# Two trunk layers on one chip: projection tiles reordered around the convolution, fewer pooling products, loads at the phase boundary moved

## The edit

- Stage A2: in every block the values come first; in the last two blocks V and GB of both stand joined ahead of all 16 QM tiles. Convolution groups begin after the 19th tile of A2, four in every five tiles. The layer norm's statistics are taken in two halves (LH while the convolution runs, LW after it). LT goes only among the last two blocks.
- Bias heads: five (NET) are made in A2; heads 5 to 7 are loaded into space of their own at the end of A2 and made during prompts' attention.
- Loads: keys of all eight prompt tiles go ahead of the queries; the cached keys wait for the first gates, and the first layer-1 modulation weights wait for prompt tile 2; the second residual tile no longer waits for the first to land. The base of the gates (bg) is loaded after the values of the fourth block. Cached values, gate and modulation weights and the band table are laid out by the host so that each row of a load is contiguous (`values_with_ones`, `column_blocks`).
- Pooling: the window product of one channel tile takes 6 matmuls for prompts and 7 or 8 for samples, in place of 8 and 11 or 12.

```diff
+NET = 5
+
...
 def order_a2():
+    items = [("UWL",)]
+    for i, s in enumerate(A2[:-2]):
+        nt = len(STA[s][1])
+        items += [("V", s, 0)] + [("GB", s, c) for c in range(4)] + [("QM", s, 0)]
+        for k in range(1, nt):
+            items += [("V", s, k), ("QM", s, k)]
+        items += [("QM", s, k) for k in range(nt, 8)]
+        if STA[s][0] == 0:
+            items += [("KT", s, jj) for jj in range(nt)]
+    for s in A2[-2:]:
+        for c in range(4):
+            items += [("V", s, c), ("GB", s, c)]
+    items += [("QM", s, k) for s in A2[-2:] for k in range(8)]
     out = []
...
+    g = m = et = slot = cvs = 0
+    lh, lw, lx = [("LH", w) for w in range(33)], [("LW", w) for w in range(33)], [("LX", w) for w in range(33)]
     lr, lt = [("LR",)], [("LT", grp, c) for grp in range(7) for c in range(4)]
...
+    after = []
+    for n, item in enumerate(items):
+        kind = item[0]
+        out.append(item)
+        if kind == "UWL":
+            continue
+        s = item[1]
+        i, nt = POS[s], len(STA[s][1])
+        out += after
+        after = []
+        if kind == "QM":
+            after = [("QB", s, item[2])] + ([("SQ", s, item[2] // 4)] if item[2] % 4 == 3 else [])
+        if (i < 5 and item == ("V", s, nt - 1)) or (i >= 5 and item == ("GB", s, 3)):
+            out.append(("SV", s))
+            if i == 3:
+                out.append(("BGL",))
+        slot += 1
+        late = i >= 5 and kind == "QM"
+        if slot > 19 and g < NGRP:
+            cvs += 1
+            if cvs % 5 != 0:
                 out.append(("CV", g))
                 g += 1
...
+        if kind != "KT" and g >= 19 and lh:
+            k = 2 if kind == "GB" or g == NGRP else 1
+            out += lh[0:k]
+            del lh[0:k]
+        elif kind != "KT" and g == NGRP and not lh:
+            if lw:
+                k = 3 if kind == "GB" else 2
+                out += lw[0:k]
+                del lw[0:k]
+            elif lr:
+                out.append(lr.pop())
+            else:
+                k = 3 if kind == "GB" else 2
+                out += lx[0:k]
+                del lx[0:k]
+                k = 0
+                while k < (2 if i >= 5 else 0) and lt and 33 - len(lx) > conv_cols(lt[0][1])[1][-1][0]:
+                    out.append(lt.pop(0))
+                    k += 1
+        if i >= 4 and not late:
+            if et < NET and (kind, item[2]) in {4: (("V", 1), ("V", 3)), 5: (("V", 0), ("V", 2)), 6: (("V", 0),)}[i]:
                 out.append(("ET", et))
                 et += 1
...
+            if (i == 4 and (kind, item[2]) in (("GB", 0), ("GB", 2), ("QM", 1), ("QM", 5))) or (i >= 5 and (kind, item[2] % 2) == ("GB", 1)):
                 out.append(("M", m))
                 m += 1
...
+        if item == ("QM", A2[-2], 1):
+            out.append(("EL0",))
+        if item == ("QM", A2[-1], 0):
+            out.append(("KL0",))
+        if item == ("QM", A2[-1], 4):
+            out.append(("QL0",))
+        nxt = items[n + 1][1] if n + 1 < len(items) else None
+        if i < 5 and nxt != s and i + 2 < len(A2):
             out.append(("HL", A2[i + 2]))
...
+    assert g == NGRP and m == 8 and et == NET and not lh + lw + lr
...
     w1 = [[("W1L", k)] for k in range(8)]
     cw = [[("CW", k, n)] for k in range(8) for n in range(2)]
-    out = spread(att_steps(0, 8), [[("XR", 0), ("XR", 1)]] + [[]] * 9 + out_steps(0, 4))
+    first = [[("XR", 0), ("XR", 1)]] + [[]] * 9 + out_steps(0, 4)
+    for at, h in ((1, 5), (5, 6), (9, 7)):
+        first[at] = first[at] + [("ET", h)]
+    out = spread(att_steps(0, 8), first)
     out += spread(att_steps(8, 12), after_tiles(out_steps(4, 8), mods[:32], 4))
     out += spread(att_steps(12, 16), after_tiles(out_steps(8, 13), mods[32:48], 4) + w1[:2])
...
+    EBR = {h: REG[:, at:at + 3328].bitcast(F32) for h, at in ((5, 0), (6, 8192), (7, 11520))}
...
         ci, tiles = SUPC[s]
         return tiles[jj] if ci == 0 else 8 + tiles[jj]
 
-    def bands_c(s, jj):
+    def bands_c(s):
 
         ci, tiles = SUPC[s]
-        m, t, c0 = tile_c(s, jj), tiles[jj], jj * 128
-        first = t % 2 == 0 if ci == 0 else t == 0
-        last = t % 2 == 1 if ci == 0 else False
-        base = 0 if ci == 0 else 16
-        out = [(m, slice(c0, c0 + 128), base + (4 if first else 8), slice(0, 128))]
-        if not first:
-            out.append((m - 1, slice(c0, c0 + 8), base, slice(0, 8)))
-        if not last:
-            out.append((m + 1, slice(c0 + 120, c0 + 128), base + 12, slice(120, 128)))
-        return out
+        m = tile_c(s, 0)
+        if ci == 0:
+            return [(m + 1, 120, SECOND, 136, 1), (m + 3, 376, SECOND, 136, 1), (m, 0, FIRST, 120, 1), (m + 2, 256, FIRST, 120, 1),
+                    (m, 120, FIRST + 120, 16, 1), (m + 2, 376, FIRST + 120, 16, 1)]
+        at = START if tiles[0] == 0 else INNER + 8
+        out = [(m + 1, 120, INNER, 144, 1), (m + 3, 376, INNER, 136, 1), (m, 0, at, 120, 1), (m + 2, 264, INNER + 16, 112, 1),
+               (m, 120, at + 120, 16, 1), (m + 2, 248, INNER, 16, 2), (m + 4, 504, INNER, 8, 1)]
+        return out + ([(m - 1, 0, INNER + 136, 8, 1)] if tiles[0] else [])
+
...
                 for g in range(5):
                     conv_weights(sp, g)
+            elif lab[0] == "BGL":
                 for r in range(4):
                     sp.dma_start(out=G[:, r, :], in_=bg[:, (r // 2) * 1024:(r // 2 + 1) * 1024]).then_inc(*bg_in.landed(r))
             elif lab[0] == "HL":
                 if g + 5 < NGRP:
                     sp.wait_ge(*cv_mm.of(g))
                     conv_weights(sp, g + 5)
-            elif lab[0] == "KVL":
+            elif lab[0] == "EL0":
+                sp.wait_ge(*lt_mm.of(6, 3))
+                for h in range(NET, 8):
+                    sp.dma_start(out=EBR[h], in_=ebias[:, h * 1664:(h + 1) * 1664]).then_inc(*ebr_in[h].landed(h))
+            elif lab[0] == "KL0":
                 sp.wait_ge(*m_mm.of(7))
-                sp.wait_ge(*mm_a.of(*last_a2(A2[-2])))
+                sp.wait_ge(*mm_a.of("QM", A2[-2], 7))
+                for j in range(8):
+                    load_keys(j)
+            elif lab[0] == "QL0":
                 sp.wait_ge(*mm_a.of("QM", A2[-1], 3))
                 for n in range(4):
-                    if n % 2 == 0:
-                        load_keys(n)
-                        load_keys(n + 1)
                     load_queries(n)
                 for n in range(4):
-                    load_keys(n + 4)
                     load_gates(n)
             elif lab[0] == "ET":
...
-                    sp.wait_ge(*et_done.of(7))
+                    sp.wait_ge(*et_done.of(NET - 1))
                     for st in store_qk:
                         sp.wait_ge(*st.total())
                 if n >= 2:
                     sp.wait_ge(*(y0_done if is_sample(n - 2) else y0sq_done).of(n - 2))
-                if n >= 1:
-                    sp.wait_ge(*xr_in.of(n - 1))
-                sp.dma_start(out=XR[n % 2][:], in_=src).then_inc(*xr_in.landed(n))
+                sp.dma_start(out=XR[n % 2][:], in_=src).then_inc(*xr_in[n % 2].landed(n))
             elif lab[0] == "FIN":
                 n = lab[1]
...
 
         def mod_load(m):
-            pool.dma_start(out=WAQ[m % 2][:], in_=wav[0][:, :, 2048 + m * 128:2176 + m * 128]).then_inc(*waq_in[m % 2].landed(m))
+            pool.dma_start(out=WAQ[m % 2][:], in_=w_gate_0[m].rearrange("p (k n) -> p k n", k=8)).then_inc(*waq_in[m % 2].landed(m))
+
+        def mod1_load(m):
+            pool.dma_start(out=WAR1[m % 3], in_=w_mod_1[m].rearrange("p (k n) -> p k n", k=8)).then_inc(*war_in[m % 3].landed(m))
...
+                        pool.wait_ge(*mm_a.of("GB", s, 3))
...
 
         pool.wait_ge(*mm_a.of(*last_a2(A2[-1])))
+        pool.wait_ge(*gb_in[3].of(3))
         pool.dma_start(out=CK, in_=ckT.rearrange("(c p) k -> p c k", p=128)).then_inc(*ck_in.landed("CK"))
-        pool.wait_ge(*cvo_done.of("CV"))
-        for j in range(4):
-            pool.dma_start(out=CV[:, j, :, 0:64], in_=cvv[j * 128:(j + 1) * 128, :].rearrange("p (h d) -> p h d", h=8)
-                           ).then_inc(*cv_in.landed(j))
-
-        def mod1_load(m):
-            what, j = MODS1[m]
-            col = (2048 if what == "g" else 0) + j * 256
-            pool.dma_start(out=WAR1[m % 3], in_=wav[1][:, :, col:col + 256]).then_inc(*war_in[m % 3].landed(m))
+        pool.wait_ge(*phase_a_dve.of("end"))
+        pool.dma_start(out=CV[:].rearrange("p j h d -> p (j h d)"), in_=cvv).then_inc(*cv_in.landed("CV"))
+        pool.wait_ge(*et_done.of(5))
+        pool.wait_ge(*av_mm.of(2, 3))
+        for m in range(3):
+            mod1_load(m)
 
         w1v = w_in_1.rearrange("(k p) n -> p k n", p=128)
         wutv = w_uT.rearrange("(k p) n -> p k n", p=128)
-        pool.wait_ge(*phase_a_dve.of("end"))
-        for m in range(3):
-            mod1_load(m)
...
+                    pool.wait_ge(*et_done.of(7))
...
```

(111 more changed lines are left out.)

3 lines of the change are left out of this document (1 added, 2 removed).

## What the kernel has to compute

```python
u = a * sigmoid(b)
y = depthwise_conv31(u) + conv_b;  y = silu(layer_norm(y))
q, k = rms_norm(q), rms_norm(k)                  # per head of 64
o_prompt = softmax(q k^T) v                      # prompts: 256 tokens each
o_sample = softmax([q k_win^T + bias, q k_ctx^T]) [v_win; v_ctx]   # 8x16 window and 512 cached keys
x = x + gate * (concat(y * silu(ga), o * silu(gb)) @ w_out)
```

```python
u, g = split(h @ w_in_1)
d = window_mean(u) - u
x = x + gate * (((d @ pool_w) * pool_scale * silu(g)) @ w_out_1)
```

## Where the time went without the edit

| what | value |
|---|---|
| time, median of 3 | 1122.83 us (1122.72 to 1123.96) |
| the profiled execution's own time | 1132.46 us |
| its span, slowest core | 1130.5 us (the cores: 1114.0 to 1130.5) |
| TensorE busy in the span | 956.7 us (85%) |
| ScalarE, VectorE busy | 576.3 us, 529.3 us |
| granted TensorE clock, mean | 0.956 on that core |
| 180 to 228 us (end of A1, start of A2) | TensorE 45.07 of 48 us, clock 1.00 |
| 228 to 290 us (A2, convolution) | TensorE 55.44 of 62 us, clock 0.94 |
| 290 to 380 us (A2) | TensorE 81.32 of 90 us, clock 0.98 |
| 760 to 1130 us (late B, and C) | TensorE 340.60 of 370 us, clock 0.98 |

### Profiler output for the unedited kernel

One profiled execution on the slowest core, in us unless ns is written; L12 is line 12 of the kernel. 1 busy time (PEld: TensorE's weight loads), 2 busy tenths in 40 slices (PEclk: granted clock), 3 DMA queues, 4 the chain that ended last, 5 costly groups with the idle time before them and its releaser, 6 DMA issues.

```text
span 1130.5 us, 22539 instructions; the slowest of 8 cores (1114.0 to 1130.5 us)
## 1 busy us (share of the span) xinstructions
PE 956.7 (85%) x8048; PEld 494.0 (44%) x8048; DVE 529.3 (47%) x922; ACT 576.3 (51%) x887; POOL 83.4 (7%) x125
## 2 busy tenths in 40 slices
PE   0499999989999779674688996899798999899997
PEld 0344455445555334332245543445344545445453
DVE  2533443233455865532355544666521535253447
ACT  2166665551626465773377774778534543516130
POOL 2010000001010110002001020000000000000001
PEclk9999999998999989995899998999999999999999
DMA  9978891898874484279979879462274031230203
GB/s 276 337 253 191 201 211 47 238 262 255 230 247 123 100 216 87 98 139 220 217 190 192 179 149 224 158 219 96 93 212 87 22 129 65 86 134 16 94 20 131
DMA packets 92571, 182.14 MB, mean 161 GB/s; under 512 B 19560, under 2 KB 58616, under 8 KB 89264
## 3 DMA queue, kind: packets, MB, share of 16 engines
q1 hardware_dynamic: 48112, 126.05, 36.6%
q0 software_dynamic: 44352, 54.66, 24.0%
HBM read 152.04 MB, written 52.46 MB: 181 GB/s over the span
## 4 chain that ended last, share of the span: by engine, by line
PE 62%; DMA 16%; DVE 7%; ACT 6%; issue 5%; SPq 2%; DVEq 0%; ACTq 0%; POOLq 0%
PE psd L1056 11%; PE psd L1066 10%; PE psd L1237 7%; PE psd L1207 7%; PE psb L1171 7%; PE psd L1123 4%; DMA XY<-xs 3%; PE psd L1142 3%; PE psd L1196 3%; DMA FB<-w_first 3%; DMA KV<-ebias 2%; PE psb L992 2%; DMA YR<-sY 2%; DMA WAR<-sW 2%; DVE BNS L1622 2%
## 5 line engine op out<-in xcount | busy, mean ns | idle before, releaser
L1410 ACT ACTIVATE PT<-psd 128x768 bf16<-128x768 f32 (+1 forms) x236 | 178.1, 774 | 101.3 <-PE psd L1123 99.0
L1056 PE MATMUL psd<-HT,W0B 128*128 128x512 bf16 (+2 forms) x672 | 153.2, 376 | 3.6 <-DVE QKT L1592 1.5
L1056 PEld LDWEIGHTS psd<-HT,W0B 128*128 128x128 bf16 x672 | 63.1, 101 | 70.0 <-issue 14.0
L1237 PE MATMUL psd<-WO,ZGA 128*128 128x512 bf16 x384 | 84.8, 379 | 0.0
L1592 DVE SCALAR_TENSOR_TENSOR QKT<-psd,PRM,TMP 128x512 bf16<-128x512 f32 (+2 forms) x56 | 39.9, 712 | 84.5 <-ACT TMP L1358 84.5
L1066 PE MATMUL psd<-WAR,HT 128*128 128x512 bf16 x352 | 77.1, 379 | 1.8 <-DVE REG L1553 1.3
L1171 PE MATMUL psb<-W0B,ZGA 128*128 128x512 bf16 x200 | 62.6, 401 | 17.4 <-DVE XY L1717 8.2
L1123 PE MATMUL psd<-W0B,KW 64*128 64x128 bf16 x792 | 53.1, 228 | 24.9 <-DMA W0B<-sQ 18.7
L1717 DVE TENSOR_TENSOR XY<-psb,G 128x512 f32<-128x512 f32 x50 | 34.5, 690 | 72.6 <-PE psb L1171 72.4
L1347 ACT ACTIVATE SQ<-psd 128x512 bf16<-128x512 f32 (+2 forms) x56 | 31.3, 559 | 70.0 <-PE psd L1056 67.7
L1066 PE MATMUL psd<-W0B,HT 128*128 128x512 bf16 x280 | 64.2, 379 | 2.8 <-DVE KV L1604 2.8
(11 more groups left out here) (175 smaller groups left out, 1633.7 us busy)
## 6 DMA issues: line engine op xcount, KB each, us to landing
WAR<-sW SPq DMA_DIRECT2D x34, 480.0 KB, 9.0
sY<-XY SPq DMA_DIRECT2D x25, 512.0 KB, 3.1
REG<-xs SPq DMA_DIRECT2D x19, 512.0 KB, 7.7
XY<-xs SPq DMA_DIRECT2D x17, 512.0 KB, 5.7
FA<-w_first SPq DMA_DIRECT2D x8, 1024.0 KB, 22.9
YR<-sY SPq DMA_DIRECT2D x16, 512.0 KB, 6.8
KV<-ebias SPq DMA_DIRECT2D x8, 832.0 KB, 6.2
FB<-w_first SPq DMA_DIRECT2D x6, 1024.0 KB, 25.9
```

The source lines that it names most:

```text
L1056: mm = pe.matmul(ps[:, :N], lhsT=w[:, k, col:col + 128], rhs=hT[:, k, :N], start=(k == 0), stop=(k == 7))
L1237: mm = pe.matmul(ps[:, :], lhsT=Z1[s % 2][:, k, jj * 128:(jj + 1) * 128], rhs=WO1[:, k, n * 512:(n + 1) * 512], start=(k == 0), stop=(k == 7))
L1410: act.activation(out=pt[:, :, 3 * gi:3 * gi + k, :].rearrange("p h a b -> p h (a b)"), in_=bank_s.tile(*lab)[:, :, :k * 128], func=AF.Exp) ...
```

## Expected

TensorE was taken to bound the changed stages, except where ScalarE's chain, a load or the boundary stops it. 1122.8 - 20 (boundary) - 16 (A2) - 4 (pooling) = 1083 us, placed at 1087 for possible returns, range 1066 to 1108.

## Measured

The edit saved 1.5% of the run time.

The kernel after took 1110.83 us (median) beside 1123.39 us for the kernel before, measured together; the ratio of the two is 0.9851, with a 95% interval of 0.9821 to 0.9881, so about 17 us or 1.5% faster. (Executions in which one die ran at a lower clock are in these medians but not in the ratio.) The forecast was 1087 us, and the measured time lies above its range.

A forecast was written before the change was run, and what follows sets the result against it.

The forecast's parts named there:

- A2: forecast -16 us: Stage A2: about half of TensorE's 33 us of waits should go, 16 us; the start of each QM run stays.
- half of 33 us of waits: A2: TensorE stood 20.3 us for QM's Exp and Ln chain, 7.9 for LT's chain, 5.2 for convolution weights.
- the joined blocks: A2's last blocks: may be VectorE's, busy 72.20 of 120 us before the boundary, with two LT per tile beside layer norm.
- The boundary: forecast -20 us: Between A2 and attention: keys ahead and loads moved away save 20 of 40 possible us; bytes and last normed tile remain.
- 40 us of room in a window of 60 us: Boundary, 500 to 560 us: TensorE worked 29.74 of 60 us at clock 0.66, about 20 us at full clock.
- the three bias loads out of the way: Boundary: the change takes three bias loads out of the way, part of the 20 us expected there.
- Pooling: forecast -4 us: Pooling product: six to eight wider matmuls replace 12 taking 0.43 us; 0.08 us off each of 48, about 4 us.
- The way to the other side: First sample tiles: late loads stop TensorE as long as the old boundary, VectorE paces joined blocks; about 1128 us, slower 0.05.

The follow-up runs named there:

- its two variants with A2 unchanged: The kernel before with the new pooling product alone, ratio 0.9954, and the kernel before with the loads' part alone, ratio 0.9945.

## Looking back

### Why the prediction was wrong

It forecast 1087 us, with 20 us off at the boundary between stage A2 and the attention, 16 in A2 and 4 in the pooling product. Measured were 1110.8 us and a ratio of 0.9851. The direction and the places were right, all three terms were too large, and the reason given for A2 was mostly the wrong one. Below, a bias head is the exponential of one head's relative bias on ScalarE; QM are the tiles of q and k, and LT the products that turn the convolution's output; the boundary runs from the last product of A2 that sums squares to the first attention product with cached values. Stage times are medians over the eight cores of one profiled execution.

**The main cause of the measured gain** is waiting of TensorE that ended in two places, and they weigh about the same.

- In A2 it is three of the eight bias heads that left. With all eight put back there and all else of the change kept (the heads' own loads went back with them), the kernel took 0.993 of the time of the kernel before instead of 0.985, and the mean span of its cores was 8.7 +- 2.2 us longer, out of the 18.5 us of the whole change. A2 ended at 503.7 us in place of 492.9, which is where it ended before the change (502.9).
- At the boundary it is the wait for queries, which fell from 18.4 to 5.3 us (means of the cores). The kernel with the heads put back in A2 keeps this part: its boundary took 55.8 us where the kernel before took 67.2.

A head occupies ScalarE for 1.7 to 1.8 us, and in A2 its load can start only when the head before it is done (9.43 us in one case), while ScalarE's share of the QM tiles stands behind it. Beside the prompts' attention the three heads cost little: the boundary took 54.2 us with them and 55.8 us without, though TensorE's waits for the Exp of the prompts' scores were 3.3 us with them and 1.3 us without.

**A2: forecast -16 us, measured about -10** (7 to 11, as the kernel before and its two variants with A2 unchanged end it at 500.2 to 503.5 us). The prediction credited half of 33 us of waits to three things together: LT kept out of the QM run, three heads fewer, and the base of the gates loaded later. The failing step is the first of them: it counted the waits of LT and QM as gone because the two were parted. With the new order and as many heads as before, A2 gained nothing. TensorE's waits in it, means of the cores, in us:

| kernel | QM for ScalarE | LT and gate modulation for ScalarE and VectorE | all waits in A2 |
|---|---|---|---|
| the kernel before | 22.1 | 11.0 | 43.0 |
| new order, all eight heads in A2 | 12.7 | 21.1 | 40.9 |
| the changed kernel, five heads in A2 | 7.1 | 19.5 | 34.0 |

What the order took from the QM run it gave back among the joined value and gate tiles, and what went away for good went with the heads. On the slowest core of the changed kernel the gate modulation product waited 8.3 us for LT's SiLU, and LT waited 5.8 us for VectorE's layer norm and 3.8 us for ScalarE. What the later load of the gates' base gave was not tried by itself. A part of the reason stands in ScalarE's timeline of the changed kernel (start, duration, instruction):

```profile
434.93 1.42 ACT L1359 ACTIVATE TMP<-psb,SM 128x490 f32<-128x490 f32 x2 [3.58 <-PE psb L1043]
436.36 1.28 ACT L1401 ACT_TABLE_LOAD   x1
437.66 0.74 ACT L1401 ACTIVATE WAR<-KV 128x640 bf16<-128x640 f32 x1
438.30 1.04 ACT L1402 ACTIVATE WAR<-KV 128x1024 bf16<-128x1024 f32 x1
439.36 1.28 ACT L1351 ACT_TABLE_LOAD   x1
440.66 0.60 ACT L1351 ACTIVATE GBT<-psd 128x512 bf16<-128x512 f32 x1
```

A bias head (Exp) placed between two SiLU operations pays a load of ScalarE's function table of 1.28 us on either side, 2.56 us on top of its own 1.8. From the beginning of stage A2's convolution to the first scores there are 13 such loads in the changed kernel and 11 in the kernel before, and 15 with all heads back in A2. The Trainium skill ("ScalarE: Activation LUTs", What ACT_TABLE_LOAD costs) states about 1283 ns for the load itself, and the trace agrees with 1.28 us. The same section of the Trainium skill adds a drain of about 1380 ns to each switch; in these lines the load starts 0.01 us after the instruction before it and the next follows within 0.02 us, so no drain shows. Joining SiLU work in one block saves switches only if no Exp stands in it.

The prediction had named the joined blocks as a risk, but for VectorE alone. In them (405 to 463 us on the slowest core) TensorE worked 40.15 of 58 us at a clock of 0.85, VectorE 31.41 and ScalarE 33.68: no engine was full, and TensorE waited for the handing over between ScalarE and VectorE.

**The boundary: forecast -20 us, measured -13** (67.2 to 54.2 us). The mechanism was right: with the loads' part alone (contiguous rows, cached and modulation loads later, the second residual load freed) the boundary took 59.8 us, and with the new order, the heads' move and the keys ahead alone 59.6. What was mis-sized is the share that would go. The prediction read 40 us of room in a window of 60 us; that window began 8 us before A2's end on its core and ended 17 us before the first product with cached values, but over the whole boundary the room is much the same: in the prompts' part TensorE was busy 40.3 us at a clock of 0.77, by estimate 31 us of work at full clock, out of 67.2. Of these 36 us about a third went, not half. The waits for queries fell by 13.1 us, but the others, for the last normed tile, the Exp of the scores and VectorE, grew from 7.8 to 10.3 us, and the clock of the prompts' part only came up to 0.85. The two parts of the change partly cure the same waits for queries (9.3 us left with the loads alone, 11.3 with the order alone, 5.3 with both, so 9.1, 7.1 and 13.1 us gone), while over the boundary they nearly add: 7.4, 7.6 and 13.0 us. Nor were the three bias loads out of the way, as the prediction had it: they are issued just ahead of the keys, and without them the stretch before the first scores fell from 5.9 to 3.6 us.

**Pooling: forecast -4 us, measured about -2.** One product did get shorter as read, by 0.10 us for eight matmuls in place of twelve, and TensorE's busy time in stage C fell by 5.3 us, but its waits rose by 1.3 us with pooling alone and by 2.2 us in the whole change. From its first to its last product the stage is about 1.8 us shorter with the new product, over all kernels measured, and with this part alone the mean span of the cores fell by 2.3 +- 0.9 us. The step that failed is that the saving of each product would arrive in full.

**A term that was not in the sum:** the loads' part makes GpSimd's closing DRAIN 2.0 us longer (6.4 to 6.5 us in place of 4.5), after all other work. No run shows which of its edits does it.

**The way to the other side** that was named, late modulation and cached loads that stop TensorE at the first sample tiles, did not come: samples took 226.6 us against 229.1, and from the end of A2 on the only loads for which TensorE waited, on any core, are those of queries.

By the mean span of the cores, the new order with its heads gave 16.0 us, the loads 3.7 and the pooling 2.3, which makes 22, and all together gave 18.5 +- 2. The difference of 3.5 us is not clear of the errors, so these runs do not show by the whole time whether the parts overlap.

### What to carry to other kernels

When tiles are reordered and a side task is moved in one change, put the side task back alone: here the elaborate order gained nothing in its stage without the move, and three exponentials moved to a stage where ScalarE had room gained about nine microseconds. Waits of one view must not be credited as gone because their partner is moved; ask what the same instruction will wait for in its new place, and what function table stands around it. When one wait shrinks, the next one behind it shows, so credit a share of the room and not the wait itself. Compare a stage from its own first to its own last product: a change elsewhere had moved the program's end by 2.0 us and hid most of what the pooling product gained.

### What was not expected of the hardware

- Cores of one execution of one program lie far apart (1114.0 to 1130.5 us in one execution, 1083.5 to 1111.3 us in another), and the slowest lies 7 to 11 us above their mean, by kernel. The time is that of the slowest, so a part of each gain can hide in that spread.
- GpSimd's last instruction, a DRAIN, took 4.4 to 4.5 us in the kernels with the old loads and 6.4 to 6.5 us in those with the new ones. What made it longer is open.
- Short stops can cost more than their length. With the three heads back in A2, TensorE's waits there grew by 6.9 us, and the same matmuls were busy 3.7 us longer, at a mean granted clock of 0.94 against 0.95 (1.2 GHz for part of the time in place of 2.4). But the length of the waits does not set the clock alone: the kernel before had 43.0 us of waits in A2 and a clock of 0.96.
